# Second FFN product of a hybrid decoder layer: weight rows taken in pairs, with a semaphore of its own for the first half of the output columns

### What does this kernel compute?

```python
D_MODEL, D_FF = 1024, 4096
...
def _layer(x, pos, p, past):
    ...
    x = x + merged @ p['w_out']
    h = _rmsnorm(x, p['norm_ffn_w'])
    x = x + jnp.square(jax.nn.relu(h @ p['w_ffn1'])) @ p['w_ffn2']
    return x, (kc, vc, ks, vs, win_k, win_v, s5_re, s5_im)
```

### What was edited?

TensorE takes the slices in pairs: both slices of a pair for half 0, then both for half 1. `multiplied` is raised when half 1 of a slice is done; a new semaphore `half_done` is raised once in a pass, when half 0 has its last slice. ScalarE waits for `half_done` before it copies half 0 out. Both engines copy their accumulator out after slice 1 of the next pass and no longer after slice 3.

```diff
@@ -2748,6 +2748,7 @@
         w_ld, a_ld, x_ld, stored = [sem("w_ld0"), sem("w_ld1")], sem("a_ld"), sem("x_ld"), sem("stored")
         w_high, w_split, a_high, a_split, multiplied = (sem(n) for n in ("w_high", "w_split", "a_high", "a_split", "multiplied"))
         taken, backed, y_set, zeroed = [sem("taken0"), sem("taken1")], sem("backed"), sem("y_set"), sem("zeroed")
+        half_done = sem("half_done")
         block = ctx.enter_context(nc.Block())
         first = lambda q: isinstance(q, int)
 
@@ -2800,18 +2801,23 @@
             def body(q):
                 for m, c in enumerate(chunks):
                     pe.wait_ge(w_split, NK * q + m + 1)
-                    for k in range(KC):
-                        n = KC * m + k
-                        pe.wait_ge(a_split, KF * q + n + 1)
+                    for pair in range(0, KC, 2):
                         for f in range(2):
-                            if n == 0 and not first(q):
+                            if m == 0 and pair == 0 and not first(q):
                                 pe.wait_ge(taken[f], q)
-                            for e, (wp, ap) in enumerate(TERMS):
-                                for b, (at, cols) in enumerate(CHUNKS):
-                                    ins = pe.matmul(ps[f][:, b, 0:cols], w[m % 2][wp][:, k, f * P:(f + 1) * P],
-                                                    a[n % AB][ap][:, at:at + cols],
-                                                    start=(n == 0 and e == 0), stop=(n == KF - 1 and e == 2))
-                        ins.then_inc(multiplied, 1)
+                            for k in (pair, pair + 1):
+                                n = KC * m + k
+                                if f == 0:
+                                    pe.wait_ge(a_split, KF * q + n + 1)
+                                for e, (wp, ap) in enumerate(TERMS):
+                                    for b, (at, cols) in enumerate(CHUNKS):
+                                        ins = pe.matmul(ps[f][:, b, 0:cols], w[m % 2][wp][:, k, f * P:(f + 1) * P],
+                                                        a[n % AB][ap][:, at:at + cols],
+                                                        start=(n == 0 and e == 0), stop=(n == KF - 1 and e == 2))
+                                if f == 1:
+                                    ins.then_inc(multiplied, 1)
+                                elif n == KF - 1:
+                                    ins.then_inc(half_done, 1)
                     if not first(q) and m < G:
                         back_to_rows(q - 1, m)
 
@@ -2822,7 +2828,10 @@
 
         def take(eng, copy, q, f):
 
-            eng.wait_ge(multiplied, KF * q + KF)
+            if f == 0:
+                eng.wait_ge(half_done, q + 1)
+            else:
+                eng.wait_ge(multiplied, KF * q + KF)
             if not (first(q) and q == 0):
                 eng.wait_ge(backed, G * q)
             for b, (at, cols) in enumerate(CHUNKS):
@@ -2844,8 +2853,8 @@
                         if not (first(q) and n < AB):
                             act.wait_ge(multiplied, KF * q + n - AB + 1)
                         copy(a_hi[n % AB][:], aT[:, KC * c + k, :]).then_inc(a_high, 1)
-                    if m == 0 and not first(q):
-                        take(act, copy, q - 1, 0)
+                        if n == 1 and not first(q):
+                            take(act, copy, q - 1, 0)
 
             passes(act, body)
             take(act, copy, PASSES - 1, 0)
@@ -2871,8 +2880,8 @@
                         dve.wait_ge(a_high, KF * q + n + 1)
                         dve.tensor_tensor(a_lo[n % AB][:], aT[:, KC * c + k, :], a_hi[n % AB][:].bitcast(F32),
                                           ALU.subtract).then_inc(a_split, 1)
-                    if m == 0 and not first(q):
-                        take(dve, dve.tensor_copy, q - 1, 1)
+                        if n == 1 and not first(q):
+                            take(dve, dve.tensor_copy, q - 1, 1)
                     if not first(q) and 1 <= m <= G:
                         add(q - 1, m - 1)
 
```

### What did one profiled run look like?

One profiled execution on the slowest core, in us unless ns is written; L12 is line 12 of the kernel. 1 busy time (PEld: TensorE's weight loads), 2 busy tenths in 40 slices (PEclk: granted clock), 3 DMA queues, 4 the chain that ended last, 5 costly groups with the idle time before them and its releaser, 6 DMA issues. The chain is left out here.

```text
span 2726.9 us, 45105 instructions
## 1 busy us (share of the span) xinstructions
PE 2444.5 (90%) x17738; PEld 2046.3 (75%) x17738; DVE 1149.8 (42%) x2109; ACT 782.7 (29%) x1499; POOL 173.8 (6%) x249
## 2 busy tenths in 40 slices
PE   4994876999967779999969999897999998999998
PEld 2552666999954457777747888643999998999998
DVE  1552872555534556766723121022222122555554
ACT  1121142444423334444412011011211112444442
POOL 0000231111012100000000000010000000000000
PEclk9997986999869979988989999999999998999999
DMA  5005301333144520000011111221211112112122
GB/s 197 20 0 157 62 3 66 125 126 142 56 168 183 205 76 1 1 1 0 0 49 36 47 27 43 77 77 58 72 39 46 46 40 87 47 39 73 46 72 73
DMA packets 133719, 183.11 MB, mean 67 GB/s; under 512 B 21952, under 2 KB 111744, under 8 KB 125088
## 3 DMA queue, kind: packets, MB, share of 16 engines
q1 hardware_dynamic: 114624, 91.09, 11.7%
q0 software_dynamic: 13664, 85.46, 8.2%
q10 hardware_dynamic: 5312, 4.96, 0.5%
HBM read 162.46 MB, written 23.16 MB: 68 GB/s over the span
## 5 line engine op out<-in xcount | busy, mean ns | idle before, releaser
L2872 DVE TENSOR_TENSOR f_a_lo<-aT,f_a_hi 128x1088 fp32r<-128x1088 f32 x128 | 164.3, 1290 | 122.7 <-ACT f_a_hi L2834 121.7
L1288 PE MATMUL c_h_ps<-c_xT_hi,c_w_hi 64*128 64x256 f32 (+1 forms) x1152 | 201.2, 314 | 0.9 <-ACT c_xb L1415 0.6
L2811 PE MATMUL f_ps<-f_a_hi,f_w_hi 128*128 128x384 f32 (+1 forms) x768 | 173.9, 335 | 18.1 <-DVE f_a_lo L2872 10.9
L1288 PE MATMUL c_h_ps<-c_xT_lo,c_w_hi 64*128 64x256 f32 (+1 forms) x1152 | 189.6, 294 | 0.0
L1288 PE MATMUL c_h_ps<-c_xT_hi,c_w_lo 64*128 64x256 f32 (+1 forms) x1152 | 189.4, 293 | 0.0
L2834 ACT ACTIVATE f_a_hi<-aT 128x1088 fp32r<-128x1088 f32 x128 | 141.2, 1109 | 144.3 <-PE f_ps L2811 144.3
L2658 PE MATMUL e_ps<-e_h_hi,e_w_hi 128*128 128x384 f32 (+1 forms) x768 | 170.2, 329 | 11.5 <-DVE e_h_lo L2705 11.5
L2811 PE MATMUL f_ps<-f_a_lo,f_w_hi 128*128 128x384 f32 (+1 forms) x768 | 172.1, 332 | 0.0
L2811 PE MATMUL f_ps<-f_a_hi,f_w_lo 128*128 128x384 f32 (+1 forms) x768 | 171.7, 332 | 0.0
L2658 PE MATMUL e_ps<-e_h_lo,e_w_hi 128*128 128x384 f32 (+1 forms) x768 | 169.7, 329 | 0.0
L2658 PE MATMUL e_ps<-e_h_hi,e_w_lo 128*128 128x384 f32 (+1 forms) x768 | 169.7, 329 | 0.0
(11 more groups left out here) (449 smaller groups left out, 4725.9 us busy)
## 6 DMA issues: line engine op xcount, KB each, us to landing
aT<-in_w_ffn SPq DMA_DIRECT2D x32, 512.0 KB, 4.1
f_w<-in_w_ffn SPq DMA_DIRECT2D x32, 512.0 KB, 3.4
m_w_g<-in_w_in SPq DMA_DIRECT2D x16, 512.0 KB, 5.1
w_qkv<-in_w_in SPq DMA_DIRECT2D x8, 652.0 KB, 18.9
scratch_x<-o_x POOLq DMA_DIRECT2D x9, 512.0 KB, 4.8
hT<-scratch_x POOLq DMA_DIRECT2D x4, 1152.0 KB, 7.2
scratch_hT_kept<-hT SPq DMA_DIRECT2D x1, 4352.0 KB, 19.0
hT<-scratch_hT_kept SPq DMA_DIRECT2D x1, 4352.0 KB, 13.9
```

The lines of the kernel that those rows point to most:

```text
L1288: ins = pe.matmul(h_ps[:, h, 0:n], w1_parts[wp][rows, v, 2 * c + l + CS * half, :], xT[c % RING][xp][rows, l * n + half:l * n + half + n], ...
L2811: ins = pe.matmul(ps[f][:, b, 0:cols], w[m % 2][wp][:, k, f * P:(f + 1) * P], a[n % AB][ap][:, at:at + cols], start=(n == 0 and e == 0), s ...
L2872: dve.tensor_tensor(a_lo[n % AB][:], aT[:, KC * c + k, :], a_hi[n % AB][:].bitcast(F32), ALU.subtract).then_inc(a_split, 1)
```

### How long did it take before?

| | us |
|---|---|
| median of 3 runs | 2719.43 |
| lowest and highest run | 2711.71, 2727.99 |
| profiled execution, its own time | 2728.51 |
| span of its trace | 2726.9 |
| TensorE matmul busy (PE) | 2444.5 (90%) |
| TensorE weight load busy (PEld) | 2046.3 (75%) |
| VectorE busy (DVE) | 1149.8 (42%) |
| ScalarE busy (ACT) | 782.7 (29%) |
| GpSimd busy (POOL) | 173.8 (6%) |

### What was predicted before the run?

TensorE was taken to bound the second FFN product, stopping only at pass ends. Three boundaries at 12.0 us plus 0.7 us of tail gave 12.7 us, from 2719.4 to 2706.7 us, range 2698 to 2716.

### Faster or slower?

Change in run time: -0.48%.

| | before | after |
|---|---|---|
| median of 22 runs, us | 2726.26 | 2713.16 |
| lowest to highest run, us | 2711.71 to 2737.88 | 2702.09 to 2723.50 |
| span of the profiled execution, us | 2726.9 | 2709.6 |
| mean granted clock of TensorE | 0.927 | 0.932 |
| the product, first to last matmul, us | 405.3 | 392.8 |

The changed kernel takes 0.9952 of the time before (95% interval 0.9937 to 0.9967), about 13.1 us less. The forecast was 12.7 us less.

What follows compares the result with a forecast made beforehand.

Steps and rivals of the forecast that it cites:

- TensorE waits 2.4 us for the copy of accumulator 0 at each boundary: Second FFN product, three pass boundaries: TensorE idles 2.38 us each, 7.1 us in all; the change should remove it.
- The granted clock falls to 0.55 behind the wait: Behind each pass boundary: 18 matmuls, 3.0 us at full pace, took 4.59 us; 1.6 us per boundary should go.
- Three boundaries cost 12.0 us: Second FFN product: idle time 2.4 plus slow stretch 1.6 makes 4.0 us per boundary, 12.0 us for three.
- the ring of four split slices: Rival in the second FFN product: ring runs dry at each pair, 0.3 us in 64 pairs, 19 us; 2726 us.
- the loop's branch: Weaker rival at pass boundaries: a branch hidden under the wait is laid bare, keeps the clock's dip; about 2714 us.
- The tail gains 0.7 us: Kernel's end: ScalarE's copy leaves the tail, VectorE's copy and the adds remain; an estimated 0.7 us gained.
- The time is 2706.7 us, and the gain lies just below 0.5%: Whole kernel: 12.7 us less; chances 0.37 for faster by over 0.5% (13.6 us), 0.59 within it, 0.04 slower.

### Why was the prediction right, and where its sizes were off?

The main cause of the gain is that TensorE's wait at the three pass boundaries went, and the slow clock behind it with it. The second product of the FFN, from first to last matmul, fell from 405.3 to 392.8 us, by 12.5 us, in one traced execution of each kernel; the median of the whole kernel over 22 runs fell by 13.1 us (2726.26 to 2713.16 us, ratio 0.9952, interval 0.9937 to 0.9967).

- **TensorE waits 2.4 us for the copy of accumulator 0 at each boundary, 7.1 us in all, and the change removes the wait.** Right. The copy of about 1.2 us now ends 1.7 us ahead of the pass's end, and no wait of the product for it is left. Only together do the two parts of the change remove the wait. With the pairs and the early semaphore but the copy still behind the split of slice 3, the product took 405.6 us: ScalarE keeps its program order and could not use the early end. With the copy's earlier place alone it took 397.7 us, since three waits of 1.46 us remained.
- **The granted clock falls to 0.55 behind the wait, which costs 1.6 us more per boundary.** Right. Putting 15 useless matmuls into each wait kept the clock at 1.00 and shortened the product by 4.9 us. Of these 4.5 us lie at the three boundaries, against 3 x 1.6 = 4.8 us by the forecast; the forecast's 1.6 us itself was there, 18 matmuls taking 3.0 us in place of 4.59, but the added matmuls filled slightly more than the wait. The copies and the load of weights that run there stayed, so they are not what made the matmuls slow. The Trainium skill's page "TensorE: Matmul & The Clock Gate", section "Loop structure matters more than you think", counts VectorE's copy out of PSUM between two tiles as harmless to a warm TensorE if the next matmuls follow immediately. The trace agrees on that condition: where they followed at once the clock stayed at 1.00, and where they had to wait 2.38 us for ScalarE's copy it fell.
- **Three boundaries cost 12.0 us.** The term was slightly too small: the product gained 12.5 us, 0.2 us of it in the first pass, ahead of any boundary. The forecast added the idle time as the profile lists it (2.38 us). From the start of the last three matmuls of a pass (2404.95 us) to that of the first three of the next (2407.99 us) 3.04 us passed where 0.50 us is the pace, so a boundary lost 2.54 us there; with the slow stretch that makes 4.1 us, or 12.4 us for three.
- **The paired order does not make the ring of four split slices run dry.** Right. The rival by which it would, at 19 us of added waits, did not occur: the changed product waits only once, at its start (11.3 us, 10.9 us before). No cost of the loop's branch appeared either, as the next pass's matmuls start 0.50 us behind the last ones.
- **The tail gains 0.7 us.** It gained 1.3 us: the end of the last matmul is 13.7 us ahead of the kernel's end, in place of 15.0 us. The forecast counted the earlier start of the first add, which was indeed 0.7 us. The rest is that the last nine transposes of the kernel before ran at a lowered clock, 0.54, and took 2.28 us, and now take 1.76 us at 1.00. Whether the change is the cause of that part stays open. In the kernel with the useless matmuls in the waits, whose tail has the old order and the same waits ahead of them, the nine transposes ran at 1.00 (the window below), and the tail took 14.4 us. Against that one, at the same clock, the changed tail is 0.8 us shorter, about the forecast's 0.7 us.

```profile
2713.90:2715.90 2.00, 1.36 (x9) 0.99 (x9) 1.43 (x4) 0.00 (x0) 0.00 (x0) 1.00 0.00 0
```

- **The time is 2706.7 us, and the gain lies just below 0.5%.** The forecast of 2706.7 us was worked out from a median of 2719.4 us in three runs; over 22 runs the kernel before stands at 2726.3 us. The absolute time, 2713.2 us, is therefore 6.5 us above the forecast, and within its range, which ends at 2716 us, by 2.8 us only. The difference (13.1 us against 12.7 us) is hardly touched by this. That the gain of 0.48% lies on the side of the 0.5% that was called the likelier is partly luck, as the margin is much smaller than the interval.

### What carries over to other kernels?

Where an accumulator must be copied out before it can be filled again, let it end ahead of its neighbour, and check that the engine that copies can get there: an earlier semaphore is worth nothing while the copy stands behind an instruction that waits for the later event. Price such a wait as the idle time plus what the clock takes behind it, and from start to start of the matmuls on either side. A partial remedy that keeps the wait short enough for the clock to stay up (here 2.4 to 1.5 us, 7.6 of 12.5 us) can already bring more than half.

### What did the runs show of the hardware?

- Three waits of 2.38 us in a stream of matmuls that was dense otherwise were each followed by a stretch of 3 to 4 us at a granted clock of mostly 0.5 to 0.6, the 1.2 GHz level. Three waits of 2.47 to 2.48 us in the kernel with the pairs but the late copies were so too (0.50). Three waits of 1.46 us were followed by a clock of 1.00, the 2.4 GHz level. What lies between was not tried.
- Useless matmuls in place of the idle time kept the clock up and made the product shorter by 4.5 us at its three boundaries. The time of the whole kernel shows this at the edge of its interval only (ratio 0.9983, 0.9966 to 1.0000).
- The clock can fall after the work is nearly over, and the waits alone do not tell when. Three kernels have the same short groups of transposes behind the last matmul, with waits of 1.38, 0.46 and 0.30 us: the last nine ran at 0.54 in the kernel before, at 0.59 in the one with the earlier copies alone, and at 1.00 in the one with the useless matmuls. With the first eight transposes close behind the matmuls they ran at 1.00 in both kernels that have this order, although one wait of 1.28 us remained. Each is a single execution, and it is not shown that the order of the work keeps the clock up there.
